# A third bank for turned probabilities in a two-layer attention kernel

**Profile.** The page is one execution under the profiler, slowest core; times in us unless marked ns, Lnnn a source line. Parts: engine busy times, 40 slices in busy tenths (PEclk is TensorE's granted clock), DMA queues, the critical chain, the costliest instruction groups (busy, mean ns, idle before and its releaser), DMA issues. The chain is left out here.

```text
span 1302.5 us, 21542 instructions
## 1 busy us (share of the span) xinstructions
PE 1274.2 (98%) x8582; PEld 1237.2 (95%) x8582; DVE 707.5 (54%) x1386; ACT 442.4 (34%) x866; POOL 505.3 (39%) x543
## 2 busy tenths in 40 slices
PE   9999999999999999999999999999999999999997
PEld 8999999999999999989999999889999999998997
DVE  7457462456345453475343289456665666667145
ACT  7324232223222232243114233244443444336211
POOL 0344433525162425243674756431122122137422
PEclk9999999999999999999999999999999999999998
DMA  7231222222131312042523128912211211114412
GB/s 246 74 112 46 78 64 84 70 70 78 50 102 40 97 54 66 26 155 100 182 87 116 53 70 268 289 51 68 59 44 53 76 51 47 51 58 170 164 53 84
DMA packets 55507, 120.66 MB, mean 93 GB/s; under 512 B 12512, under 2 KB 30432, under 8 KB 55152
## 3 DMA queue, kind: packets, MB, share of 16 engines
q1 hardware_dynamic: 52400, 109.88, 25.4%
q0 software_dynamic: 2432, 8.78, 2.5%
q10 hardware_dynamic: 576, 0.63, 0.2%
HBM read 80.57 MB, written 35.89 MB: 89 GB/s over the span
## 5 line engine op out<-in xcount | busy, mean ns | idle before, releaser
L85 PE MATMUL psum<-act,fox_slot_hi 128*128 128x358 f32 (+1 forms) x552 | 183.5, 332 | 1.5 <-DVE act L1057 1.5
L86 PE MATMUL psum<-act,fox_slot_hi 128*128 128x358 f32 (+1 forms) x552 | 180.2, 326 | 0.0
L87 PE MATMUL psum<-act,fox_slot_lo 128*128 128x358 f32 (+1 forms) x552 | 180.0, 326 | 0.0
L1398 POOL TENSOR_SCALAR fox_rows<-fox_f_keys,fox_f_query 128x144 f32<-128x144 f32 (+3 forms) x64 | 51.6, 806 | 185.4 <-PE psum L723 182.2
L85 PEld LDWEIGHTS psum<-act,fox_slot_hi 128*128 128x128 f32 x552 | 104.1, 189 | 2.8 <-issue 2.2
L86 PEld LDWEIGHTS psum<-act,fox_slot_hi 128*128 128x128 f32 x552 | 104.2, 189 | 0.0
L87 PEld LDWEIGHTS psum<-act,fox_slot_lo 128*128 128x128 f32 x552 | 104.1, 189 | 0.0
L912 ACT ACTIVATE fox_rows<-fox_rows,fox_neg_max 128x144 f32<-128x144 f32 (+3 forms) x64 | 50.6, 791 | 103.2 <-DVE fox_neg_max L1147 102.3
L934 ACT ACTIVATE fox_pT_hi<-psum 128x512 fp32r<-128x512 f32 (+3 forms) x112 | 52.4, 504 | 92.9 <-PE psum L723 92.7
L85 PE MATMUL psum<-fox_slot_hi,act 128*128 128x256 f32 (+1 forms) x288 | 81.1, 282 | 0.0
L87 PE MATMUL psum<-fox_slot_hi,act 128*128 128x256 f32 (+1 forms) x288 | 81.0, 281 | 0.0
(11 more groups left out here) (417 smaller groups left out, 3931.8 us busy)
## 6 DMA issues: line engine op xcount, KB each, us to landing
out<-fox_key SPq DMA_DIRECT2D x8, 536.0 KB, 2.7
mix_resid<-in_xT SPq DMA_DIRECT2D x8, 536.0 KB, 3.8
resid_b<-mix_resid SPq DMA_DIRECT2D x8, 536.0 KB, 2.9
q_nope<-mla_nope SPq DMA_DIRECT2D x8, 536.0 KB, 4.8
mla_query<-q_nope SPq DMA_DIRECT2D x8, 536.0 KB, 3.9
mla_end_y<-resid_b SPq DMA_DIRECT2D x8, 536.0 KB, 6.7
fox_f_keys<-f_cum SPq DMA_DIRECT2D x8, 520.0 KB, 4.2
fox_stage<-in_fox_wg SPq DMA_DIRECT2D x8, 512.0 KB, 3.7
```

Source lines behind the costliest of these rows:

```text
L85: pe.matmul(out, lh, rh, start=start and k == 0, stop=False)
L86: pe.matmul(out, lh, rl, start=False, stop=False)
L87: last = pe.matmul(out, ll, rh, start=False, stop=stop and k == n - 1)
L1398: chain(pool.tensor_scalar(row[:, KEY_META:KEY_META + live], f_keys[h % 2][:, 0:live], 1.0, f_query[:, i + 1, h:h + 1], ALU.mult, ALU.add))
```

**Starting point.**

- median of 3 runs: 1304.0 us (1303.35 to 1304.68)
- the profiled execution's own time: 1304.28 us
- its span in the profile: 1302.5 us
- granted TensorE clock, mean: 0.995
- TensorE matmul busy: 1274.2 us (98%), 8,582 instructions
- VectorE busy: 707.5 us (54%)
- GpSimd busy: 505.3 us (39%)
- ScalarE busy: 442.4 us (34%)
- turns in the forgetting heads (line 723): 352, from 90.5 to 591.8 us
- turns in the latent heads (line 2529): 352, from 860.5 to 1197.3 us

**Computes.**

```python
def fox_core(q, k, v, fq, fk, mask):            # forgetting heads
    decay = ...fq[..., :, None] - ...fk[..., None, :]
    logits = einsum('bqhd,bkhd->bhqk', q, k) * A_HEAD_DIM ** -0.5 + decay
    p = softmax(where(mask, logits, NEG))
    return einsum('bhqk,bkhd->bqhd', p, v)

def mla_core(q_nope, q_rope, k_nope, k_rope, v, mask):   # latent heads
    logits = (einsum('bqhn,bkhn->bhqk', q_nope, k_nope)
              + einsum('bqhr,bkr->bhqk', q_rope, k_rope)) * MLA_SCALE
    p = softmax(where(mask, logits, NEG))
    return einsum('bhqk,bkhv->bqhv', p, v)
...
x = x + (o * silu(g)) @ w_out
```

**Patch.** Bank 2, which otherwise takes the third score piece and a part of the small scores, becomes a third bank for turned groups. In the latent heads all groups go through the three banks by turns. In the forgetting heads a table gives each group the bank whose last use lies furthest back: of three banks for tiles 0 to 5, of two for tiles 6 and 7 and for the small turn. New waits keep the score pieces and the turned groups in bank 2 apart: the third score piece of tile 7 waits for the last turned group there; a turned group of tile 6 or 7 in the latent heads waits for the row maximum of tile 7; and in the forgetting heads a turned group in bank 2 waits for the head's small row maximum.

```diff
--- before.py
+++ after.py
@@ -138,6 +138,26 @@
         return self.at[use] // self.banks
 
 
+class Placed:
+
+
+    def __init__(self, order, choice):
+        self.place, self.count, self.previous = {}, {}, {}
+        users = {}
+        for n, use in enumerate(order):
+            b = min(range(choice(use)), key=lambda q: users[q][-1][0] if q in users else -1)
+            held = users.setdefault(b, [])
+            self.place[use], self.count[use] = b, len(held)
+            self.previous[use] = held[-1][1] if held else None
+            held.append((n, use))
+
+    def bank(self, use):
+        return self.place[use]
+
+    def nth(self, use):
+        return self.count[use]
+
+
 def mla_pieces(i):
 
     used = P * (i + 1) + N_META
@@ -216,7 +236,7 @@
 
 
     bank = m.bank
-    PT, O, PJ = bank[3:5], bank[5], bank[6:8]
+    PT, O, PJ = [bank[3], bank[4], bank[2]], bank[5], bank[6:8]
     ident = m.ident
     PAIRS = HEADS // 2
     SMALL_KEYS = SMALL + PAST
@@ -229,7 +249,7 @@
     for h in range(HEADS):
         for i in range(8):
             turn_order += ([("small", h)] if i == 0 else []) + [(h, i, g) for g in range(len(prob_groups(i)))]
-    turn = Uses(turn_order, 2)
+    turn = Placed(turn_order, lambda use: 3 if use[0] != "small" and use[1] < 6 else 2)
     split_turns = Uses([u for u in turn_order if u[0] != "small"], 1)
     value_order = Uses([u for u in proj_order if u[0] == "V"], 1)
     gate_order = Uses([u for u in proj_order if u[0] == "G"], 1)
@@ -333,7 +353,7 @@
         key_taken, key_rounded, key_split, key_stored = sem("key_taken"), sem("key_rounded"), sem("key_split"), sem("key_stored")
         query_taken, query_rounded, query_split = sem("query_taken"), sem("query_rounded"), sem("query_split")
         gate_tanhed, gate_ready = sem("gate_tanhed"), sem("gate_ready")
-        turn_full, turn_rounded, turn_split = [sem("turn_full0"), sem("turn_full1")], sem("turn_rounded"), sem("turn_split")
+        turn_full, turn_rounded, turn_split = [sem(f"turn_full{n}") for n in range(3)], sem("turn_rounded"), sem("turn_split")
         scores_full, max_done, exp_done, inv_done, probs_ready = sem("scores_full"), sem("max_done"), sem("exp_done"), sem("inv_done"), sem("probs_ready")
         decay_ready, f_loaded = sem("decay_ready"), [sem("f_loaded0"), sem("f_loaded1")]
         s_scores_full, s_max_done, s_exp_done, s_inv_done, s_ready = sem("s_scores_full"), sem("s_max_done"), sem("s_exp_done"), sem("s_inv_done"), sem("s_ready")
@@ -573,10 +593,11 @@
                     pe.wait_ge(gate_taken, gate_order.at[(kind, h, c)] + 1)
 
             def turn_bank_free(use):
-                before = turn.at[use] - 2
-                if before < 0:
+                last = turn.previous[use]
+                if turn.bank(use) == 2:
+                    pe.wait_ge(s_max_done, use[0] + 1)
+                if last is None:
                     return
-                last = turn_order[before]
                 if last[0] == "small":
                     pe.wait_ge(s_turned, last[1] + 1)
                 else:
@@ -682,6 +703,9 @@
                 qc = SMALL + P * i
                 for p in range(pieces):
                     k0 = first + p * w - KEY0
+                    if p == 2:
+                        held = [use for use in turn_order if use[0] == h and use[1] < 6 and turn.bank(use) == 2]
+                        pe.wait_ge(turn_split, split_turns.at[held[-1]] + 1)
                     last = three_pass(pe, bank[p][:, 0:w], [(query_hi[:, qc:qc + P], query_lo[:, qc:qc + P], key_hi[:, k0:k0 + w], key_lo[:, k0:k0 + w])])
                 last.then_inc(scores_full, 1)
 
@@ -1575,7 +1599,7 @@
     c_parts = [(KEY0, KEY_FIRST + W3), (KEY_FIRST + W3, KEY_FIRST + 2 * W3), (KEY_FIRST + 2 * W3, KEYS)]
 
     proj = Uses(projection_order(), 2)
-    turn = Uses([(h, i, g) for h in range(HEADS) for i in range(8) for g in range(len(prob_groups(i)))], 2)
+    turn = Uses([(h, i, g) for h in range(HEADS) for i in range(8) for g in range(len(prob_groups(i)))], 3)
     rounded = Uses([u for u in projection_order() if u[0] != "G"], 1)
 
     with ExitStack() as st:
@@ -1667,7 +1691,7 @@
         kw_first, g_first, own_turned, own_taken, own_beside = sem("kw_first"), sem("g_first"), sem("own_turned"), sem("own_taken"), sem("own_beside")
         proj_full, proj_free = [sem("proj_full0"), sem("proj_full1")], [sem("proj_free0"), sem("proj_free1")]
         proj_rounded = sem("proj_rounded")
-        turn_full, turn_free = [sem("turn_full0"), sem("turn_full1")], [sem("turn_free0"), sem("turn_free1")]
+        turn_full, turn_free = [sem(f"turn_full{n}") for n in range(3)], [sem(f"turn_free{n}") for n in range(3)]
         turn_rounded = sem("turn_rounded")
         scores_full, max_done, exp_done, probs_ready, inv_done = sem("scores_full"), sem("max_done"), sem("exp_done"), sem("probs_ready"), sem("inv_done")
         out_full, out_ready, out_stored = sem("out_full"), sem("out_ready"), [sem("out_stored0"), sem("out_stored1")]
@@ -2509,6 +2533,8 @@
                 for p in range(pieces):
                     out = bank[p][:, 0:w]
                     k0 = first + p * w - KEY_FIRST
+                    if p == 2:
+                        pe.wait_ge(turn_free[2], sum(turn.bank(use) == 2 for use in turn.at if use < (h, 6, 0)))
                     three_pass(pe, out, [(query_hi[:, qc:qc + P], query_lo[:, qc:qc + P], key_hi[:, k0:k0 + w], key_lo[:, k0:k0 + w])],
                                stop=False)
                     c0 = first + p * w - KEY0
@@ -2525,6 +2551,8 @@
                     b, nth = turn.bank((h, i, g)), turn.nth((h, i, g))
                     if nth:
                         pe.wait_ge(turn_free[b], nth)
+                    if b == 2 and i >= 6:
+                        pe.wait_ge(max_done, 8 * h + 8)
                     for s, k in enumerate(blocks):
                         last = pe.transpose(PT[b][:, P * s:P * s + P], probs[n % 2][:, P * k:P * k + P], ident[:, :])
                     last.then_inc(turn_full[b], 1)
```

**Outcome.** Faster: a run takes 0.95% less time than it did.

The kernel after takes 1293.05 us (median of 6 runs, 1291.43 to 1294.30), the kernel before 1303.72 us beside it (6 runs): a ratio of 0.9905, 95% interval 0.9881 to 0.9930, or 10.7 us faster. I had forecast 1300.7 us. The profiled execution of after took 1291.43 us, that of before 1304.28 us, so the two profiles lie 12.8 us apart, 2 us more than the medians.

A forecast was written before the change was run, and what follows sets the result against it. The prediction took TensorE to bound both stages: 1304.0 - 3.3 (latent heads) - 0.2 (last forgetting head) + 0.2 (added waits) = 1300.7 us, range 1299.0 to 1303.6 us.

The forecast's parts named there:

- the added waits: On the row maximum and ahead of the third score piece: should be over when TensorE arrives; 0.2 us taken off.
- the waits listed for TensorE's matmuls: Waits for VectorE's subtraction: 5.1 us in 8 latent-head places, 2.3 us in 3 forgetting-head places; all a third bank can remove.
- The step from tile 6 to tile 7 of a latent head: Tile 7's first turn takes a free bank, the second should not wait: 0.47 us in seven heads, 3.27 us together.
- The last latent head gives nothing.: Its 1.83 us bank wait wins nothing: the score products still wait 0.31 us for the row maximum, so VectorE limits.
- The last forgetting head: Tile 5's 0.75 us falls but probably goes to the next wait; tile 7's 1.12 us stays; 0.2 us counted.
- The feared wait ahead of the third score piece: Sharing its bank, it waits about 0.4 us for tile 5's last turn in 16 heads: 6.4 us lost, 1307 us; slower: 0.07.

**Why the prediction was wrong.**

The change made the kernel 10.7 us faster (1303.72 to 1293.05 us); 3.3 us were forecast. The direction was right, and so was the mechanism of the bank: TensorE had waited for VectorE's subtraction, and a third bank took the wait away. The bank's own gain was mis-sized, and another gain, which the bank did not make, was not seen. Of the 7.4 us that the forecast lacked, 3.4 lie in the forgetting heads, 1.9 in the first seven latent heads, 1.9 in the last latent head and 0.2 in the price of the added waits.

**The step that failed: the waits listed for TensorE's matmuls were taken as "all that a third bank can remove".** They summed to 7.4 us, and of them I counted 3.3 for the latent and 0.2 for the forgetting heads. When every matmul of one profile is set beside the same matmul of the other, the first seven latent heads became 5.2 us shorter and the forgetting heads 3.6 us, 8.8 us in all. This is the main cause of the outcome: bank waits that the list did not hold. With the third bank in the latent heads alone the same 5.2 us came (1296.90 us), in the forgetting heads alone the same 3.6 us (1297.54 us). The list was too short because the idle time ahead of a matmul is not all of the gap that TensorE had open, as I had put it: it begins only at the modelled end of the matmul before it. A turn's matmul is drawn 0.27 us long, while turns that wait for nothing start 0.11 us apart. So a turn held for up to 0.16 us shows nothing, and a longer one shows about that much too little. Turn by turn this comes out: the first turn of tile 7 moved 0.63 us forward where 0.47 us of idle time stood, and the two turns of a forgetting head 0.24 (0.3 with the matmul behind it) and 0.20 us, where 0.07 and 0.05 us stood, too short for the list. The weight loads of the same turns, drawn 0.14 us long, showed it before the change: 0.65 and 0.26 us idle at the step from tile 6 to tile 7 of a latent head, and 0.31 and 0.40 us at the two turns of a forgetting head. Most of these gaps are labelled "issue", not as a wait for VectorE. That those of the forgetting heads were bank waits is shown by the kernel that gave the third bank to just two groups of each of these heads, the second of tile 3 and the first of tile 5, and to no latent head: it took 1297.72 us, the kernel with all of tiles 0 to 5 of these heads took 1297.54. One gap of a weight load can also say too much: of the 0.40 us only 0.20 were won.

The page of the profile had a warning. Matmul busy time was 1274.2 us of the 1302.5 us span, 28 us free; weight loads were busy for 1237.2 us, 65 us free. After the change these are 22 and 53 us: the free time by weight loads fell by 12.3 us, much as the span did (12.8), that by matmuls by 6.3. The Trainium skill says in "Perfetto Trace Analysis", section "Identifying the Most-Contended Engine", that matmul busy share is not a good measure of how close TensorE is to its limit, because pipelined matmuls look smaller in the trace, and that the busy share of the weight loads is one to use. This case's numbers agree: 12.3 us against 12.8.

**The step from tile 6 to tile 7 of a latent head**, which was to give 0.47 us in each of seven heads, was read rightly in the main: the first turn of tile 7 took the free bank, and ScalarE and VectorE moved forward with it. The second was to wait for nothing and waited 0.18 us; the 0.26 us ahead of the third, which the forecast had not named, went too. The step was worth 0.73 us a head.

**"The last latent head gives nothing."** TensorE waited 1.83 us there for a bank, and I had put this at nothing, since the scores behind it still waited 0.31 us for VectorE. The head gave 1.9 us, but not by the bank. With the whole change and two banks in that head the kernel took 1292.51 us, as much as with three. With two banks everywhere and eight instructions more on TensorE, the profile had the 1.9 us too, and the wait was gone; with three banks and 244 instructions more, chosen so that with the 12 of the change they fill one 16 KB load of instructions, a wait was back at the same turn (2.60 us, for the scaled rows). In the kernel before, such a load began together with the second of seven loads that SyncE issues for the end of the layer; the first two issues took 2.01 us in place of 0.81, the second load's last part landed 1.7 us later after the first issue than in the kernel after, and ScalarE, VectorE and TensorE stood one behind the other. VectorE's row scaling, begun late, also ran 1.85 us in place of 0.66. In the kernel after and in every kernel with 4 to 12 instructions more, that load of instructions began 1.7 to 2.0 us ahead of the issues. I had taken VectorE as the limit there and not asked what had made it late: the 1.50 us that ScalarE waited for the load stood in its timeline.

**The last forgetting head, and the added waits.** I had expected the 0.75 us wait at tile 5 to go mostly to the next wait: the score product behind it waited 0.81 us in place of 0.31. I took off 0.2 us for the added waits; the traces show no such loss: the kernel with 244 more instructions had the same 3.6 and 5.2 us in the heads. The feared wait ahead of the third score piece, 0.4 us in each of 16 heads, did not come.

The parts sum to the difference of the medians, 3.6 + 5.2 + 1.9 = 10.7 us, but so close a fit is luck. In the four kernels that were timed beside one set of runs of the kernel before, such sums stay 0.5 to 1.5 us under the medians: 7.1 of 7.6 us with the bank in the latent heads alone, 5.5 of 7.0 in the forgetting heads alone, 5.4 of 6.8 with two groups, 10.7 of 12.0 with two banks in the last head. The rest probably lies between the layers (611 to 855 us of before), where the seven changed kernels' profiles are 0.2 to 1.9 us shorter than that of before. Most of that is the clock: from 704 to 708 us the granted clock was 0.65 in the profile of before, in that of after it was 1.00, and 1.5 of its 1.9 us were won there. No difference of the banks explains that, since two of the changed kernels had the same dip (0.70 and 0.73 from 700 to 704 us), and these two won just 0.2 and 0.3 us between the layers.

What stays open: why 4 to 12 instructions all move that load by about 2 us against the work, and how often the kernel before meets the collision on other chips. On another chip, the eight instructions with two banks everywhere were worth 1.3 us in the medians (ratio 0.9988, 0.9976 to 0.9999), with the runs of the kernel before spread from 1300.85 to 1307.29 us.

**What to carry to other kernels.**

Where TensorE is the limit, read its gaps from the weight loads, or from start to start against neighbours of the same form, and multiply by how often the place returns: 0.2 to 0.3 us that no list of matmul waits names were worth 3.6 us here. Neither reading is exact. In the forgetting heads the idle time ahead of all matmuls fell by 0.9 us and that ahead of all weight loads by 4.2, for 3.6 won; in the first seven latent heads by 3.6 and 5.5, for 5.2 won. Where a wait occurs once and is far longer than its fellows (1.83 us against 0.47), follow it back to its first cause before pricing it; it may be a collision that a change of the program's length alone moves. A gain that is the same whichever half of a change is kept belongs to neither half.

**What the runs showed of the hardware.**

A load of instructions can hold up data on the path. In the two of the eight profiles where a 16 KB load of instructions began among SyncE's issues, the first two issues took 2.01 and 1.54 us; in the six where it did not, 0.80 to 0.81 us. The last of the second load's 16 parts landed 6.50 and 8.00 us after the first issue, in the six others 4.82 to 5.03, and the next rounding waited 1.50 and 3.06 us for its data. The longer issue accounts for 1.2 and 0.7 us of that; why the data came later still, no run shows. The Trainium skill describes these loads in "Runtime: NRT & Kernel Launch", section "Instruction fetch mechanics": blocks of 16 KiB or 256 instructions, fetched through a queue of the sequencer's own, at a cost it calls "mostly hidden". The size agrees with this case: with 256 instructions more than the kernel before, a profile counts 69 such loads in place of 68. Here one such load was not hidden, and the last head lost about 1.9 us.

The length of a row scaling on VectorE depended on where in a subtraction of GpSimd it began. The kernel before, GpSimd and VectorE in the last latent head:

```profile
1178.89 2.51 POOL L1904 TENSOR_TENSOR end_o_lo<-end_o,end_o_hi 128x1072 fp32r<-128x1072 f32 x1
...
1179.98 1.85 DVE L2885 TENSOR_SCALAR mla_probs<-mla_probs,mla_row_inv 128x784 f32<-128x784 f32 x1
```

The subtraction ends at 1181.40 us, the scaling 0.43 us later. In all eight profiles GpSimd was in such a subtraction when this scaling began, and the scaling ended 0.42 to 0.43 us after the subtraction did. In the two profiles with the late load it began 1.1 us into the subtraction and took 1.85 and 1.80 us; in the six others it began 0.2 us before the subtraction's end and took 0.65 to 0.67 us. So the late data cost more than their own delay: the scaling fell into the middle of a subtraction and ran 1.2 us longer. No run changed GpSimd's work alone, so that VectorE waited for GpSimd there is read from these times and not shown by an experiment.
